# A two-layer encoder trunk on eight cores: all stages in one block, DVE work of the second layer moved, eight further raw weight places

## What was changed

All four stages stand in one block, so the barrier and cleanup after the key latents are gone. Semaphores of the weight streams are shared along the stages, and counts run on. The first four query blocks are rounded and split within the end of the key latents, and TensorE multiplies three of them there, between its last transposes. In the second layer the squares for the head norms go from DVE to ACT, with one reduction on DVE and the epsilon on GpSimd; the sum and reciprocal of the softmax denominators go to GpSimd (a power of -1); the copy of the attended output goes from DVE to ACT. The second layer gets two further raw places used like the ring's, and six laid over `qn`, the attended rows of layer 1, each used once after the x2 slabs have read them.

```diff
         self.nc, self.name, self.raw, self.blocks, self.depth, self.early = nc, name, ring, blocks, depth, early
         self.raw_depth, self.apart = (depth, False) if raw_depth is None else (raw_depth, True)
         self.gains = gains if gains is not None else [None] * len(blocks)
-        self.loaded = [nc.alloc_semaphore(f"{name}_loaded{r}") for r in range(self.raw_depth)]
+        self.counted = counted
+        self.where, self.further, self.held = [n % self.raw_depth for n in range(len(blocks))], [], {}
+        if follows is None:
+            self.loaded = [nc.alloc_semaphore(f"weights_loaded{r}") for r in range(self.raw_depth)]
+            self.hi_made, self.lo_made, self.used = (nc.alloc_semaphore(f"weights_{n}") for n in ("hi_made", "lo_made", "used"))
+            self.loads, self.base, self.used_base = [0] * self.raw_depth, 0, 0
+        else:
+            self.loaded, self.hi_made, self.lo_made, self.used = follows.loaded, follows.hi_made, follows.lo_made, follows.used
+            self.loads = [loads + follows.where.count(r) for r, loads in enumerate(follows.loads)]
+            self.base = follows.base + len(follows.blocks)
+            self.used_base = follows.used_base + (len(follows.blocks) if follows.counted else 0)
...
+    def add_places(self, places):
+
+        self.further = [place for place, _, _, _ in places]
+        free = {r: r - self.raw_depth for r in range(self.raw_depth)}
+        free.update({self.raw_depth + i: at for i, (_, at, _, _) in enumerate(places)})
+        seen = set()
+        for n in range(len(self.blocks)):
+            r = min(free, key=free.get)
+            self.where[n] = r
+            if r >= self.raw_depth and r not in seen:
+                seen.add(r)
+                self.held[n] = places[r - self.raw_depth][2]
+            free[r] = n
+            if r >= self.raw_depth and places[r - self.raw_depth][3]:
+                del free[r]
 
     def load(self, sp, n):
         if n < self.early or n >= len(self.blocks):
             return
-        if n >= self.raw_depth:
-            sp.wait_ge(self.lo_made if self.apart else self.used, n - self.raw_depth + 1)
+        earlier = [m for m in range(n) if self.where[m] == self.where[n]]
+        if earlier:
+            self.wait_free(sp, earlier[-1])
+        if n in self.held:
+            sp.wait_ge(*self.held[n])
         self.start_load(sp, n)
...
-                sp.wait_ge(x_squared, NT)
-                queries.load_early(sp)
+                for n in range(queries.ws.early):
+                    if n == TOGETHER * D // (PER_BLOCK * BANK):
+                        sp.wait_ge(x_squared, NT)
+                    queries.ws.start_load(sp, n)
...
-                        turn_kr(0, range(NT // 2))
-                turn_kr(1, range(NT // 2, NT - 1))
+                turn_kr(0, range(NT // 2))
+                pe.wait_ge(c_copied, NT - 1)
+                queries.multiply(pe, 0)
+                queries.multiply(pe, 1)
                 turn_c(NT - 1)
-                turn_kr(1, range(NT - 1, NT))
...
                 square_x(7)
+                act.wait_ge(bank_full, NT - 1)
+                queries.ws.round(act, 0)
+                queries.ws.round(act, 1)
                 round_c(6)
                 take_c(7)
                 round_kr(0)
+                queries.ws.round(act, 2)
+                queries.ws.round(act, 3)
                 round_c(7)
                 round_kr(1)
 
...
                 norm_c(6)
+                queries.ws.rest(dve, 0)
+                queries.ws.rest(dve, 1)
                 rest_c(6)
                 mean_c(7)
+                rest_kr(0)
                 norm_c(7)
+                queries.ws.rest(dve, 2)
                 dve.wait_ge(kr_normed, NT)
                 rotate(dve, nc.vector, NT - 1)
-                rest_kr(0)
+                queries.ws.rest(dve, 3)
                 rest_c(7)
                 rest_kr(1)
+
+            self.sync, self.gpsimd, self.tensor, self.scalar, self.vector = sync, gpsimd, tensor, scalar, vector
+            self.bank_full, self.c_copied, self.c_lo_made, self.kr_lo_made = bank_full, c_copied, c_lo_made, kr_lo_made
...
+                sp.wait_ge(earlier.bank_full, NT)
...
+            spare = sb("spare", [P, 2, PER_BLOCK * BANK])
+            rows_place = keep["rows_place"]
+            x2_read = (ws.used, ws.use_count(SUB * BLOCKS))
+            ws.add_places([(spare[:, i, :], AHEAD - 1 + (i + 1) / 4, (before.o_split, HEADS), False) for i in range(2)] +
+                          [(rows_place[:, i, :], SUB * BLOCKS + AHEAD + (i + 1) / 8, x2_read, True)
+                           for i in range(rows_place.shape[1])])
...
+                    nc.gpsimd.tensor_scalar(r_rows[:, :], r_rows[:, :], EPS, None, ALU.add).then_inc(rows_raised, 1)
...
-                    pool.wait_ge(inverted, u + 1)
+                    b = u % 2
+                    pool.wait_ge(exped, u + 1)
+                    if u >= 2:
+                        pool.wait_ge(p_normed, u - 1)
+                    nc.gpsimd.tensor_tensor(inverse[b][:, :], row_sum[b][:, :], sink_prob[b][:, :], ALU.add).then_inc(inverted, 1)
+                    pool.wait_ge(inverted, 2 * u + 1)
+                    nc.gpsimd.tensor_tensor(inverse[b][:, :], inverse[b][:, :], minus_one[:, :], ALU.pow).then_inc(inverted, 1)
+                    pool.wait_ge(inverted, 2 * u + 2)
...
+                def square_rows(m):
+                    act.wait_ge(rows_taken, m + 1)
+                    if m >= 1:
+                        act.wait_ge(rows_summed, m)
+                    source = rows[:, :, 0:SWKV * SWD] if m == 0 else rows[:, (m - 1) % 2, :].rearrange("p (a c) -> p a c", a=2)
+                    nc.scalar.activation(row_squares[:, :, :].rearrange("p (a h) c -> p a (h c)", a=2), source, ACT.Square,
+                                         scale=SWD ** -0.5).then_inc(rows_squared, 1)
+
+                def take_output(u):
+                    g, j = u // 2, u % 2
+                    act.wait_ge(summed, u + 1)
+                    nc.scalar.activation(o_t[g % 2][:, :, j * CHUNK:(j + 1) * CHUNK],
+                                         banks[:, OUT, 0:PAIRS * CHUNK].rearrange("p (m c) -> p m c", m=PAIRS), ACT.Copy).then_inc(o_taken, 1)
...
-                    dve.wait_ge(rows_taken, m + 1)
-                    parts = ([(rows[:, j, g * SWD:(g + 1) * SWD], j * SWKV + g) for j in range(2) for g in range(SWKV)] if m == 0 else
-                             [(rows[:, (m - 1) % 2, h * SWD:(h + 1) * SWD], h) for h in range(GROUP)])
-                    for part, to in parts:
-                        last = nc.vector.tensor_tensor_reduce(out=row_squares[:, to, :], in0=part, in1=part, scale=1.0 / SWD, scalar=EPS,
-                                                              op0=ALU.mult, op1=ALU.add, accum_out=r_rows[:, to:to + 1])
-                    last.then_inc(rows_summed, 1)
...
+                    dve.wait_ge(rows_squared, m + 1)
+                    nc.vector.tensor_reduce(r_rows[:, :], row_squares[:, :, :], AX.X, ALU.add).then_inc(rows_summed, 1)
...
-                def invert(u):
-                    b = u % 2
-                    dve.wait_ge(exped, u + 1)
-                    if u >= 2:
-                        dve.wait_ge(p_normed, u - 1)
-                    nc.vector.tensor_tensor(inverse[b][:, :], row_sum[b][:, :], sink_prob[b][:, :], ALU.add).then_inc(divided, 1)
-                    dve.wait_ge(divided, u + 1)
-                    nc.vector.reciprocal(inverse[b][:, :], inverse[b][:, :]).then_inc(inverted, 1)
...
-                def take_output(u):
-                    g, j = u // 2, u % 2
-                    dve.wait_ge(summed, u + 1)
-                    nc.vector.tensor_copy(o_t[g % 2][:, :, j * CHUNK:(j + 1) * CHUNK],
-                                          banks[:, OUT, 0:PAIRS * CHUNK].rearrange("p (m c) -> p m c", m=PAIRS)).then_inc(o_taken, 1)
...
+            latents = KeyLatents(nc, io, keep)
+            queries = Queries(nc, io, keep, latents.ws)
+            attention = LatentAttention(nc, io, keep, queries.ws)
+            second = SecondLayer(nc, io, keep, attention.ws)
...
+        queries.build(nc, attention, latents)
+        attention.build(nc, second, queries)
+        keys.close()
+        second.build(nc, attention)
+        with nc.Block() as block:
+
+            @block.sync
+            def _(sp):
+                latents.sync(sp)
+                queries.sync(sp)
+                attention.sync(sp)
+                second.sync(sp)
```

More of the change, by code:

```diff
@@ L111, in raw_slot @@
     def raw_slot(self, n):
-        return self.raw[:, n % self.raw_depth, 0:self.size(n)]
+        r = self.where[n]
+        return self.raw[:, r, 0:self.size(n)] if r < self.raw_depth else self.further[r - self.raw_depth]
+    def add_places(self, places):
[12 more added lines that the diff above has]
+                del free[r]
     def load(self, sp, n):
@@ L134, in round @@
```

(29 more changed lines are left out.)

428 lines of the change are left out of this document (211 added, 217 removed).

## What the kernel has to compute

```python
def mla_layer(x, ...):                      # layer 1; D = 2048, 16 heads
    proj = rmsnorm(x, norm_g) @ w_in
    c_q, c_kv, k_r, gate = jnp.split(proj, [512, 1024, 1088], axis=-1)
    q = (rmsnorm(c_q, q_norm_g) @ w_uq).reshape(B, S, 16, 128 + 64)
    kv = (rmsnorm(c_kv, kv_norm_g) @ w_ukv).reshape(B, S, 16, 128 + 128)
    # q and k: RMS norm per head, rope on 64 columns; v = kv[..., 128:]
    o = chunk_causal_attention(q_cat, k_cat, v, 192 ** -0.5)   # chunks of 64
    return x + (o * silu(gate)) @ w_o

def swa_layer(x, ...):                      # layer 2; 32 heads, 4 kv heads of 64
    q, gate = jnp.split(rmsnorm(x, norm_g) @ w_in, [2048], axis=-1)
    q = rmsnorm(q per head, q_norm_g)       # k_sh, v_sh: one shared K/V of x
    s = q @ k_band * 64 ** -0.5 + alibi     # window of two chunks, with sinks
    p = softmax(concat([s, sink]))[..., :-1]
    return x + ((p @ v_band) * silu(gate)) @ w_o
```

## Where the time went without the edit

| | |
|---|---|
| time, median of 2 runs | 900.86 us (899.88 to 901.83) |
| profiled execution, its own time | 898.56 us |
| its span, slowest core | 896.8 us |
| spans of the 8 cores | 888.0 to 896.8 us |
| mean granted TensorE clock | 0.982 to 0.986 |
| TensorE busy | 843.3 us (94%) |
| DVE busy | 585.9 us (65%) |
| ACT busy | 543.1 us (61%) |
| GpSimd busy | 198.6 us (22%) |
| read from HBM | 133.58 MB, 150 GB/s over the span |

### Profiler output for the unedited kernel

How to read it: one execution, slowest core, us unless ns; L and a number is a source line. 1 busy time by engine, 2 the same in 40 slices (tenths; PEclk the granted TensorE clock), 3 DMA queues, 4 the chain that set the end, 5 groups by cost and what they waited for, 6 DMA issues and landing times. The chain is left out here.

```text
span 896.8 us, 14534 instructions; the slowest of 8 cores (888.0 to 896.8 us)
## 1 busy us (share of the span) xinstructions
PE 843.3 (94%) x5530; PEld 770.6 (86%) x5530; DVE 585.9 (65%) x1116; ACT 543.1 (61%) x1132; POOL 198.6 (22%) x299
## 2 busy tenths in 40 slices
PE   6999959999999999999999999979899997989896
PEld 6999959999999999999999999969899876867774
DVE  4433346789883456555565555576689399989975
ACT  5464556688655655656665565554456577777754
POOL 0112221011015333333333333200112023221100
PEclk9999979999999999999999999999999999999999
DMA  8955357657610010000000003022788488789885
GB/s 234 229 173 213 129 193 261 195 161 239 204 69 24 26 44 27 24 25 25 24 24 24 25 24 141 25 64 91 264 281 283 147 308 277 236 262 311 266 265 209
DMA packets 42629, 135.58 MB, mean 151 GB/s; under 512 B 8000, under 2 KB 8448, under 8 KB 40896
## 3 DMA queue, kind: packets, MB, share of 16 engines
q1 hardware_dynamic: 42560, 134.65, 46.3%
HBM read 133.58 MB, written 1.05 MB: 150 GB/s over the span
## 5 line engine op out<-in xcount | busy, mean ns | idle before, releaser
L153 DVE TENSOR_TENSOR sl_second_w_pairs<-ring,sl_second_w_pairs 128x1024 fp32r<-128x1024 f32 x136 | 167.1, 1245 | 45.1 <-ACT sl_second_w_pairs L139 44.4
L139 ACT ACTIVATE sl_second_w_pairs<-ring 128x1024 fp32r<-128x1024 f32 x136 | 139.7, 1054 | 47.2 <-DMA ring<-in_oa_blocks 18.9
L172 PE MATMUL la_kv<-la_kv_w_hi,c_hi 128*128 128x256 f32 x512 | 149.1, 291 | 0.0
L174 PE MATMUL la_kv<-la_kv_w_hi,c_lo 128*128 128x256 f32 x512 | 144.6, 282 | 0.0
L173 PE MATMUL la_kv<-la_kv_w_lo,c_hi 128*128 128x256 f32 x512 | 144.5, 282 | 0.0
L182 PE MATMUL q_banks<-x_both,q_query_w_hi 128*128 128x384 f32 x320 | 94.9, 367 | 5.6 <-DVE q_query_w_lo L158 5.6
L172 PEld LDWEIGHTS la_kv<-la_kv_w_hi,c_hi 128*128 128x128 f32 x512 | 97.6, 191 | 0.2
L173 PEld LDWEIGHTS la_kv<-la_kv_w_lo,c_hi 128*128 128x128 f32 x512 | 97.7, 191 | 0.0
L174 PEld LDWEIGHTS la_kv<-la_kv_w_hi,c_lo 128*128 128x128 f32 x512 | 97.5, 190 | 0.0
L182 PE MATMUL sl_banks<-qn,sl_second_w_pairs 128*128 128x384 f32 x256 | 76.4, 369 | 5.2 <-DVE sl_second_w_pairs L153 3.0
L183 PE MATMUL q_banks<-x_both,q_query_w_lo 128*128 128x192 f32 x320 | 81.0, 253 | 0.0
(11 more groups left out here) (263 smaller groups left out, 2242.9 us busy)
## 6 DMA issues: line engine op xcount, KB each, us to landing
ring<-in_b_in_blocks SPq DMA_DIRECT2D x64, 512.0 KB, 5.2
ring<-in_gate_blocks SPq DMA_DIRECT2D x32, 512.0 KB, 5.4
ring<-in_oa_blocks SPq DMA_DIRECT2D x32, 512.0 KB, 8.2
ring<-in_ob_blocks SPq DMA_DIRECT2D x32, 512.0 KB, 6.1
ring<-in_x_rows SPq DMA_DIRECT2D x8, 1024.0 KB, 6.1
ring<-in_ukv_blocks SPq DMA_DIRECT2D x16, 512.0 KB, 3.7
ring<-in_q_blocks SPq DMA_DIRECT2D x16, 384.0 KB, 4.0
ring<-in_x_tiles SPq DMA_DIRECT2D x5, 1024.0 KB, 8.6
```

The source lines that it names most:

```text
L139: self.nc.scalar.activation(hi, raw, ACT.Copy).then_inc(self.hi_made, 1)
L153: self.nc.vector.tensor_tensor(lo, raw, hi.bitcast(F32), ALU.subtract).then_inc(self.lo_made, 1)
L172: nc.tensor.matmul(to, a_hi, b_hi, start=clear, stop=False, skip_group_check=True)
L174: return nc.tensor.matmul(to, a_lo, b_hi, start=False, stop=last, skip_group_check=True)
```

## On the chip

The edit saved 0.74% of the run time.

| | before | after |
|---|---|---|
| time, median | 901.3 us (10 runs) | 894.9 us (11 runs) |
| ratio after to before | | 0.9926, 95% interval 0.9907 to 0.9944 |
| profiled execution, its own time | 898.56 us | 894.35 us |
| its span, slowest core | 896.8 us | 892.6 us |
| TensorE busy | 843.3 us | 842.7 us |

The change wins 6.4 us, about a third of the 22 us forecast, and the time lies above the range of 871 to 888 us. A few runs of both kernels were disturbed and stand outside the ratio.

What follows compares the result with a forecast made beforehand. TensorE was taken to bound the kernel, with time to be had only where it idles, runs at its lower clock or is held back. The sum was 900.9 - 10 - 8 - 4 = 879 us, likely between 871 and 888 us.

Steps and rivals of the forecast that it cites:

- DVE bounds this stretch: Second layer, 740 to 780 us: DVE is busy 36.6 of 40 us and TensorE 35.1.
- the size of the relief: Second layer: 8 of 15 us taken off DVE count as gain; TensorE's idle time, some 5 us per 40, caps it.
- some 15 us off DVE: Second layer: squares 6.2, accumulator reads 3.1, denominators' sums 4.3 us, also reciprocals and output copies, against five reductions of 0.7 us.
- an allowance for ACT's new part: Second layer: ACT takes part of the moved work, so only 8 of 15 us are counted.
- The boundary: After the key latents: the barrier disappears; 4.1 + 5.6 + 3 - 2.7 = 10 us gained.
- TensorE's two waits of 4.1 and 5.6 us: Boundary: waits for the last rotated keys and the first split query weights, filled by query blocks and earlier splits.
- 2 to 3 us of new waiting: Boundary: the query constants still hold back DVE; 2.7 us are subtracted from the gain.
- the gain by the clock: Boundary, 112 to 140 us: about 13 us at 1.2 GHz, partly idle; lost work put at 3 us.
- 4 us were forecast for the layer's start and its end: Second layer: 2 us gained at its start and 2 us in its last stage.
- the places let loads run ahead: Second layer: further raw places let loads run ahead, but six serve once each and only two remain in the last stage.
- the two places of action: The boundary after the key latents, 10 us, and the second layer, 8 us plus 4 us.
- The way in which the forecast put a loss: Second layer: ACT waits for TensorE, delays weight rounding, loses 10 us more than the boundary wins: 911 us; slower 0.02.

## Looking back

### Why the prediction was wrong

**The main cause.** The forecast of 879 us (22 us gained) missed 894.9 us mostly in the second layer's query and gate slabs: 8 us were forecast there and 0.7 us came (126.0 to 125.3 us; 0.2 us by the medians taken core by core). The step that failed is not that DVE bounds this stretch. It does: with half of each low part left out for 56 blocks, which takes work from DVE alone, the stretch fell to 112.0 us and the kernel to 880.5 us; with 16 blocks lightened, to 118.2 or 120.1 us. The step that failed is the size of the relief. The forecast took some 15 us off DVE there and, with an allowance for ACT's new part, counted 8 us of them as won. Measured, DVE had 5.3 us less to do and waited 5.2 us more for the engines that feed it, so next to nothing was left. With all of the moved work put back on DVE the kernel took 894.1 us and the stretch 125.6 us, the same within the measurement.

**Which part costs.** With only the denominators back on DVE, and the squares and output copies left on ACT, the stretch took 127.2 us. Against everything on DVE, DVE's busy time was 4.1 us less (113.2 to 109.1 us), its waits 5.9 us more (11.3 to 17.2 us), and the stretch 1.6 us longer: by these figures the part given to ACT cost more than it relieved, and the part given to GpSimd then won 1.9 us back (127.2 to 125.3 us). They are means and medians of eight cores in one profile of each kernel, and the whole times do not tell the three kernels apart (894.1, 896.1 and 894.9 us), so this division is likely and not shown.

**Where DVE's 15 us went.** Three terms, as means of the eight cores over that stretch. The durations of the operations taken away, less the five reductions, come to 16.6 us, but the splits of the weight blocks became longer by 4.4 us in sum (74.8 to 79.2 us), and neighbouring operations overlap (131.0 us of durations in 113.3 us of busy time before), so busy time fell only from 113.3 to 108.0 us. The waits of DVE rose from 11.6 to 16.8 us: 5.3 us less work, 5.2 us more waiting. TensorE's idle time stayed, 12.1 and 11.9 us. Only the DVE results that ended its waits changed. Before, on one core from 700 to 835 us, they were:

```profile
PE sl_banks L1663 <- DVE sl_neg_max L1917: 6.3, 4, 1.8
PE sl_banks L1672 <- DVE sl_pt_lo L1934: 2.6, 4, 0.8
PE sl_banks L172 <- DVE sl_second_w_pairs L153: 2.2, 4, 1.0
```

After, the row maxima (sl_neg_max) took 6.0 us, the low parts of the probabilities (sl_pt_lo) 1.1 us and the weight splits 4.4 us. The view of DVE's waits from 700 to 835 us, one core, before and then after:

```profile
DVE sl_second_w_pairs L153 <- ACT sl_second_w_pairs L139: 15.3, 10, 3.4
DVE sl_k_twice L1877 <- POOL sl_r_rows L1573: 0.4, 1, 0.4
```

```profile
DVE sl_second_w_pairs L192 <- ACT sl_second_w_pairs L178: 17.9, 12, 3.4
DVE sl_gate_rows L1954 <- ACT sl_gate_rows L1824: 2.3, 1, 2.3
DVE sl_k_twice L1971 <- POOL sl_r_rows L1645: 1.5, 1, 1.5
DVE sl_q_both L1991 <- ACT sl_q_both L1855: 1.3, 2, 0.7
DVE sl_k_lo L1982 <- ACT sl_k_hi L1847: 1.0, 1, 1.0
```

New are the waits for ACT's gate rows, queries and keys, and a longer one for GpSimd's root (0.4 to 1.5 us). ACT now makes the squares in front of these steps, and its output copies wait in order for TensorE (3.7 us, mean of the cores). That the waits for the feeding engines take the gain back follows from the runs (DVE's work moved: nothing; DVE's work left out: 5 to 13 us; the part given to ACT alone: a loss of 1.6 us in one profile) and from these rows. A run that takes from ACT what it was given, at the same DVE, was not made.

**GpSimd beside DVE.** The forecast had no price for this. DVE's split of a block, first in the changed kernel and then with the work back on DVE:

```profile
L192 DVE TENSOR_TENSOR sl_second_w_pairs<-ring,sl_second_w_pairs 128x1024 fp32r<-128x1024 f32 x48 | 60.8, 1287 | 18.2 <-ACT sl_second_w_pairs L178 17.9
```

```profile
L192 DVE TENSOR_TENSOR sl_second_w_pairs<-ring,sl_second_w_pairs 128x1024 fp32r<-128x1024 f32 x47 | 57.1, 1225 | 14.4 <-ACT sl_second_w_pairs L178 14.3
```

That is 62 ns more per block, some 4 us over 60 blocks. One such split of 1.91 us, with what GpSimd did beside it:

```profile
743.47 1.91 DVE L192 TENSOR_TENSOR sl_second_w_pairs<-ring,sl_second_w_pairs 128x1024 fp32r<-128x1024 f32 x1 [1.59 <-ACT sl_second_w_pairs L178]
```

```profile
743.26 1.04 POOL L1662 TENSOR_TENSOR sl_probs<-sl_probs,sl_inverse 128x512 f32<-128x512 f32 x1
```

The Trainium skill, page "GPSIMD Engine Reference", section "Specifications", says that GpSimd shares its SBUF interfaces with VectorE and contends with its instructions that have two SBUF inputs; the split has two, and the trace agrees (1.22 us alone, as the mean of the 288 splits with nothing of GpSimd beside them; 1.91 us here). Not every operation of GpSimd did this: splits that ran beside its small ones only (128x4 and 128x8) took 1.22 us too. With the denominators alone back on DVE the split's mean was 1.23 us again, but the kernel took 896.1 us, no better, so this contention is a part of the lost gain and not its cause.

**The boundary.** 10 us were forecast and 5.2 came (146.0 to 140.8 us). The step that TensorE's two waits of 4.1 and 5.6 us go was right. The step that 2 to 3 us of new waiting remain was mis-sized: it is 6.2 us, and the gain by the clock, put at 3 us, was mis-sized with it, because the wait of 4.05 us brings the lower clock again. Clock by stretch on one core (seventh column), before and after:

```profile
120.00:125.00 5.00, 1.54 (x6) 1.14 (x6) 3.31 (x10) 1.08 (x2) 1.94 (x6) 0.64 0.78 294
125.00:130.00 5.00, 0.82 (x3) 0.82 (x4) 2.64 (x5) 3.66 (x6) 1.15 (x4) 0.50 0.22 46
130.00:135.00 5.00, 5.00 (x21) 5.00 (x19) 3.71 (x5) 4.11 (x4) 4.42 (x5) 0.50 0.88 279
```

```profile
135.00:140.00 5.00, 0.95 (x7) 0.80 (x6) 2.27 (x4) 4.99 (x8) 0.06 (x1) 0.98 0.07 27
140.00:145.00 5.00, 4.76 (x22) 4.42 (x22) 5.00 (x11) 4.95 (x9) 0.00 (x0) 0.68 0.82 256
```

By these rows the lower clock held, as an estimate, over 13.6 us before (twice the share missing from 1, times 5 us each), and TensorE idled in 7.6 us of those 15, so some 3 us of work were lost, as forecast. After, it holds over 3.4 us, behind the new wait, and TensorE works through it, which loses 1.7 us. So the clock gave back 1.3 us and not 3, and the new waiting took 3.5 us more than was allowed for: together 5.2 us, about the 4.8 us that are missing here. This core is one of those with the longest new waits: over the eight cores they were 4.0 to 6.4 us, 5.2 us on average, and the estimate of the work lost to the lower clock fell from 3.5 to 2.1 us. What stands there is in ACT's and GpSimd's timelines of the changed kernel:

```profile
132.86 0.60 ACT L497 ACTIVATE kr_hi<-kl_banks 128x512 fp32r<-128x512 f32 x1 [3.30 <-PE kl_banks L429]
133.49 2.77 ACT L911 ACTIVATE qr_seen<-q_seen 64x3072 fp32r<-64x3072 f32 x1
136.26 8.68 ACT L183 ACTIVATE q_query_w_pairs<-ring,x_gain 128x512 fp32r<-128x512 f32 x14
```

```profile
134.83 0.23 POOL L778 TENSOR_SCALAR q_nope_gain<-q_nope_gain 128x1 f32<-128x1 f32 x1
```

ACT waits 3.3 us for TensorE's last transposes, then copies the query mask for 2.77 us, and only then rounds block 4; GpSimd has the constants ready at 135.1 us. Neither the mask copy nor the order of blocks 4 and 5 alone is the cause: with the copy moved behind these blocks the kernel took 898.6 us, and with the two blocks split earlier 896.4 us, each time with a new wait of 3.5 to 5.2 us in front of a later product, the one with the diagonal matrix of the tokens' factors. Two things seem to hold this second wait, as read from the trace of the run with the earlier splits. GpSimd's row of constants begins only behind the key latents, and ACT, done with the mask copy at 134.9 us, waits for the last of them until 136.6 us. DVE then splits two more blocks (2.7 us) before it makes the diagonal (0.4 us). No run moved either.

**The places.** 4 us were forecast for the layer's start and its end; together 0.4 us came (x2 slabs 81.5 to 82.0 us, output slabs 54.1 to 53.2 us). The step that the places let loads run ahead failed. Loads and stores go out in one order on SP, and the store of each output slab, which waits for the slab's end, stood in front of loads of the next ones: from 842.1 to 850.3 us SP issued nothing, and over the output slabs it stood 35.4 us at these stores. With the stores, and the loads of x, six blocks later in that order, and nothing else changed, the output slabs took 48.4 us and the kernel 890.4 us (ratio 0.9895 to the kernel before). Without the further places, in the old order, it took 897.6 us. The new order without them was not run, so their part in the gain is open.

**The forecast as a whole.** Direction and the two places of action were right, the sum was not: 5.2 of 10, 0.7 of 8 and 0.4 of 4 us. The first product of the key latents also came 0.8 us later after the change and the last one 1.6 us later; the ten profiles with the change had the first product at 8.0 to 8.8 us against 7.8 us in the only one without it, and the last at 118.8 to 120.7 us against 118.6, so it may be a cost of the change of about 1 us, and its cause is open. The way in which the forecast put a loss, ACT waiting in order for TensorE, took part, but as a lost gain and not as 10 us of loss.

### What to carry to other kernels

Work moved off the bounding engine is relief only as far as the engines that feed it have slack at that point of their order: look at what it will wait for after the move, in the view of its own waits, and not only at its busy share. Before adding buffers for loads, follow the issuing queue and look for a wait, of a store or of another load, that stands in front of the loads that would fill them. The Trainium skill, page "Perfetto Trace Analysis", section "Optimization Strategy", says to find the gaps of the engine to be sped up and the semaphore that ends them; here TensorE's gaps before the change named the row maxima, the low parts of the probabilities and the weight splits (6.3, 2.6 and 2.2 us). The moved operations were none of these; they only stood among them in DVE's order, and the idle time of TensorE stayed.

### What the runs showed of the hardware

GpSimd's product of the probabilities (128x512, two SBUF inputs) and DVE's split of a weight block lengthened each other, and the one that began later paid. Alone the product took 1.04 us and the split 1.22 us. Before the change a split had begun 0.16 us ahead of each product on the core read: the split took 1.20 us and the product 1.93 us, as in all 64 products of the eight cores. After the change the product often began first, and the split behind it took 1.9 to 2.07 us (40 of the 488 splits in this stretch; before the change the longest there was 1.47 us), while the product's mean was 1.24 us. With the denominators alone back on DVE all 64 products took 1.93 us again, so it is their place, which sets when the product begins, that made the difference. The wait thus went from GpSimd to the engine that bounds the stretch.

Fewer waits of TensorE went with the higher clock. With half of the low parts left out, TensorE idled 3.2 us in the query and gate slabs instead of 11.9, and they ran at the full clock throughout, against 8.5 us at the lower level in the changed kernel and 5.5 us in the kernel before, though the products were the same. Kernels with the same code in this stretch had 8.5 to 14.9 us in one profile each, so only the first of these differences is clear. A wait of TensorE of 4 us at the boundary was followed by 3.4 us of work at 1.2 GHz on the core shown, which is to be counted beside the wait.
